# V loads placed between the blocks of P x, P x kept as a ring of two blocks, and convolution taps moved in VectorE's order

### Which function is being tuned?

```python
proj = x @ w_in                                  # -> q1q2 | k1k2 | v | glu columns
p = softmax(q1 k1 * scale + bias) - lam * softmax(q2 k2 * scale + bias)   # 8 heads, causal
attn = rms_norm(p @ v, subln_g) * (1 - lambda_init)
h = a * sigmoid(gate)                            # glu columns
h = causal_depthwise_conv31(h) + conv_b
conv = silu(layer_norm(h))
x = layer_norm(alpha * x + concat(attn, conv) @ w_out)
# PEER: 8 heads, product keys, 16 experts of 16384 per head
e, g = top16(product_scores(x @ wq, keys)), softmax(scores)
x = layer_norm(alpha * x + sum_k g_k * gelu(x . u_table[e_k]) * v_table[e_k])
```

### What was edited?

The eight V loads are no longer behind the four X loads. Two of them come behind each of the second and third X pair, four behind the last: `XOXVVXVVXVVVV`. `value_part` makes such a pair of V loads cover both column halves of the four k tiles that one X pair has made. `pxT` is a ring of 8 tiles in place of 16, and the 16 KB set free are two more raw slots (`VALUE_ROOMS`) for loads up to V's end. All heads' results add up in one PSUM bank, which two matmuls with a zero operand clear first. The tokens (`x_own`) and the parameters of both norms (`gb1`, `gb2`) are issued by ScalarE between the tiles of P x. Part 4 of `x_rest` is issued in front of unit G 20 in place of K 6. On VectorE the taps are dealt out anew: 15 taps of half 0 behind K 7 (7 there and 8 behind K 9 before), `glu_value` and `query_blocks` with them, and the convolution's norm begins earlier; `conv_sums` stand one unit earlier in TensorE's list; VectorE in place of ScalarE copies the last two heads' keys (`keep_late_keys`).

```diff
@@ -65,12 +65,17 @@
+VALUE_ROOMS = 2
...
-LOADS = ("KGGGGG" * 2 + "KGG" + "GQ" * 4 + "K" + "QQKQQKKK" + "O" * 5 + "XOXXX"
-         + "V" * 8 + "OO" + "A" * 8 + "W" * 16)
+LOADS = ("KGGGGG" * 2 + "KGG" + "GQ" * 4 + "K" + "QQKQQKKK" + "O" * 5 + "XOXVVXVVXVVVVOO" + "A" * 8 + "W" * 16)
...
+def value_part(n):
+    return n // 2 % 2, n // 4 * 2 + n % 2
@@ -101,7 +106,8 @@
-PV_BANKS = (6, 7, 0, 1)
+PX_KEPT = 8
+PV_BANK = 7
@@ -110,6 +116,7 @@
+LAST_REST = ("G", 20)
@@ -141,7 +148,7 @@
-           + [at("O", 0)] + [at("O", 3)] * 3 + [at("O", 7), at("V", KT - 1)])
+           + [at("O", 0)] + [at("O", 3)] * 3 + [at("O", 7), at("V", KT - 1)] + [at("K", 14)] * VALUE_ROOMS)
@@ -150,7 +157,8 @@
-        slots.append(min(range(ROOMS), key=lambda s: free[s]))
+        rooms = ROOMS + (VALUE_ROOMS if 2 * l + 1 <= at("V", KT - 1) else 0)
+        slots.append(min(range(rooms), key=lambda s: free[s]))
@@ -257,20 +265,23 @@
-    pxT, PX, PX_END = place("pxT", [P, KT, HEADS * OWN], F32, ACTT + KEY_SLOTS * SLOT_BYTES)
+    PX = ACTT + (KEY_SLOTS + VALUE_ROOMS) * SLOT_BYTES
+    pxT = place("pxT", [P, PX_KEPT, HEADS * OWN], F32, PX)[0]
...
-             + [MISC, KT_AT, KT_AT + SLOT_BYTES, QBLK, EX, PX])
+             + [MISC, KT_AT, KT_AT + SLOT_BYTES, QBLK, EX, PX]
+             + [ACTT + (KEY_SLOTS + n) * SLOT_BYTES for n in range(VALUE_ROOMS)])
...
-    x1, e_ = place("x1", [P, D], F32, HI)[0::2]
-    x1T, e_ = place("x1T", [P, KT, OWN], F32, e_)[0::2]
-    gb2, e_ = place("gb2", [P, 2, HALF], F32, e_)[0::2]
-    assert e_ <= HI_END
-    keysT, LATER = place("keysT", [P, 2 * PH, NK], F32, PX + SLOT_BYTES)[0::2]
+    x1T = place("x1T", [P, KT, OWN], F32, HI)[0]
+    x1 = place("x1", [P, D], F32, HI + 2 * UK * CB * 4)[0]
+    gb2, e_ = place("gb2", [P, 2, HALF], F32, HI + 4 * UK * CB * 4)[0::2]
+    assert e_ <= HI_END and wide_before(at("X", 2)) % HI_SLOTS == 2 and wide_before(at("X", 4)) % HI_SLOTS == 4
+    keysT = place("keysT", [P, 2 * PH, NK], F32, PX + SLOT_BYTES)[0]
+    LATER = ACTT + KEY_SLOTS * SLOT_BYTES
@@ -335,7 +346,7 @@
-        kT_ok = sem("kT_ok")
+        kT_ok, kT_late = sem("kT_ok"), sem("kT_late")
@@ -431,9 +442,14 @@
+            def load_rest(i):
+                if i < len(PARTS) - 1:
+                    load_x(i, x_rest, x_restT, rest_in)
...
-                window_parts(u, lambda i: load_x(i, x_tail, x_tailT, tail_in),
-                             lambda i: load_x(i, x_rest, x_restT, rest_in))
+                window_parts(u, lambda i: load_x(i, x_tail, x_tailT, tail_in), load_rest)
+                if unit(u) == LAST_REST:
+                    load_x(len(PARTS) - 1, x_rest, x_restT, rest_in)
@@ -443,9 +459,6 @@
-            sp.wait_ge(unit_used, UNITS)
-            sp.dma_start(gb2[:, :, :], gb_second).then_inc(gb2_in, 16)
@@ -665,13 +678,15 @@
-                nc.scalar.activation(pxT[:, n, :], psum[:, PX_BANKS[n % len(PX_BANKS)], :], ACT.Copy).then_inc(px_ok, 1)
+                if n >= PX_KEPT:
+                    act.wait_ge(unit_used, at("V", 4 * (b - 2) + 3) + 1)
+                nc.scalar.activation(pxT[:, n % PX_KEPT, :], psum[:, PX_BANKS[n % len(PX_BANKS)], :], ACT.Copy).then_inc(px_ok, 1)
...
-                    nc.scalar.activation(sq_junk[:, i, :], psum[:, PV_BANKS[i], 0:P], ACT.Square,
+                    nc.scalar.activation(sq_junk[:, i, :], psum[:, PV_BANK, i * P:(i + 1) * P], ACT.Square,
@@ -683,12 +698,17 @@
-                act.wait_ge(unit_used, at("V", 0))
+                act.wait_ge(unit_used, at("X", 3) + 1)
...
+            def load_last_norm():
+                act.wait_ge(unit_used, at("X", 5) + 1)
+                act.dma_start(gb2[:, :, :], gb_second).then_inc(gb2_in, 16)
...
-                act.wait_ge(unit_used, at("V", 0))
+                act.wait_ge(unit_used, at("X", 7) + 1)
@@ -779,11 +799,10 @@
             then("K", 15, keep_map, 3)
+            then("K", 15, conv_mean)
             then("K", 15, exps, 5)
+            then("K", 15, conv_squares)
             then("X", 1, keep_map, 4)
-            then("X", 1, conv_mean)
-            then("X", 1, conv_squares)
-            then("X", 1, keep_keys, 15, range(6, 8))
             then("X", 1, conv_deviation)
@@ -792,9 +811,12 @@
             for n in range(KT):
-                then("X", 5 if n < 4 else 7, keep_px, n)
-            then("V", 0, load_residual)
-            then("V", 0, load_first_norm)
+                then("X", min(n // 4 * 2 + 3, 7), keep_px, n)
+                if n == 7:
+                    then("X", 7, load_residual)
+                if n == 11:
+                    then("X", 7, load_last_norm)
+            then("X", 7, load_first_norm)
             then("V", 15, head_squares)
@@ -915,6 +937,11 @@
+                if b == 0 and r == 0:
+                    pe.wait_ge(alpha_ok, 1)
+                    for half in range(2):
+                        nc.tensor.matmul(psum[half * OWN:(half + 1) * OWN, PV_BANK, :], alpha_id[:, OWN:P], pad_s[0:OWN, :],
+                                         start=True, stop=False)
@@ -922,9 +949,9 @@
-                        last = nc.tensor.matmul(psum[c % 2 * OWN:(c % 2 + 1) * OWN, PV_BANKS[h // 2], 0:P],
-                                                pxT[:, kt, h * OWN:(h + 1) * OWN], w[:, kk, c * P:(c + 1) * P],
-                                                start=(kt == 0), stop=(kt == KT - 1))
+                        last = nc.tensor.matmul(psum[c % 2 * OWN:(c % 2 + 1) * OWN, PV_BANK, h // 2 * P:(h // 2 + 1) * P],
+                                                pxT[:, kt % PX_KEPT, h * OWN:(h + 1) * OWN], w[:, kk, c * P:(c + 1) * P],
+                                                start=False, stop=(kt == KT - 1 and h >= HEADS - 2))
@@ -976,7 +1003,10 @@
-                pe.wait_ge(kT_ok, h + 1)
+                if h < 6:
+                    pe.wait_ge(kT_ok, h + 1)
+                else:
+                    pe.wait_ge(kT_late, h - 5)
@@ -1048,10 +1078,10 @@
             then("K", 13, logits, 5)
+            then("K", 13, conv_sums, 0)
             then("K", 14, turn_maps, 4)
-            then("K", 14, conv_sums, 0)
+            then("K", 14, conv_sums, 1)
             then("K", 15, turn_maps, 5)
-            then("K", 15, conv_sums, 1)
             then("K", 15, logits, 6)
@@ -1088,7 +1118,7 @@
-                    value_unit(u, n // BLOCK_UNITS, n % BLOCK_UNITS)
+                    value_unit(u, *value_part(n))
@@ -1277,13 +1307,18 @@
+            def keep_late_keys():
+                dve.wait_ge(unit_used, at("K", 15) + 1)
+                for h in (6, 7):
+                    nc.vector.tensor_copy(kT[:, h, :], psum[:, K_BANKS[h % 4], :]).then_inc(kT_late, 1)
...
-                    nc.vector.tensor_tensor(a3[:, i:i + 2, :], psum[:, PV_BANKS[i]:PV_BANKS[i] + 2, 0:P],
+                    nc.vector.tensor_tensor(a3[:, i:i + 2, :], psum[:, PV_BANK, i * P:(i + 2) * P].rearrange("p (h c) -> p h c", c=P),
@@ -1434,39 +1469,39 @@
             then("G", 31, conv_taps, 0, 12, 16)
-            then("K", 7, conv_taps, 0, 16, 23)
-            then("K", 9, conv_taps, 0, 23, 31)
-            then("K", 9, glu_value, 1)
-            then("K", 9, query_blocks, 0)
-            then("K", 9, conv_taps, 1, 0, 2)
+            then("K", 7, conv_taps, 0, 16, 31)
+            then("K", 7, glu_value, 1)
+            then("K", 7, conv_taps, 1, 0, 4)
+            then("K", 7, query_blocks, 0)
+            then("K", 9, conv_taps, 1, 4, 7)
             then("K", 11, softmax_start, 0)
-            then("K", 11, conv_taps, 1, 2, 8)
+            then("K", 11, conv_taps, 1, 7, 12)
             then("K", 11, map_weights, 0)
             then("K", 11, softmax_start, 1)
-            then("K", 11, conv_taps, 1, 8, 14)
+            then("K", 11, conv_taps, 1, 12, 18)
             then("K", 13, query_blocks, 1)
             then("K", 13, map_weights, 1)
             then("K", 13, map_low, 0)
             then("K", 13, softmax_start, 2)
-            then("K", 13, conv_taps, 1, 14, 19)
+            then("K", 13, conv_taps, 1, 18, 23)
             then("K", 13, map_weights, 2)
             then("K", 13, map_low, 1)
             then("K", 13, softmax_start, 3)
-            then("K", 15, conv_taps, 1, 19, 24)
+            then("K", 15, conv_taps, 1, 23, 27)
             then("K", 15, map_weights, 3)
             then("K", 15, map_low, 2)
             then("K", 15, softmax_start, 4)
-            then("K", 15, conv_taps, 1, 24, 30)
+            then("K", 15, conv_taps, 1, 27, 31)
+            then("K", 15, conv_sum)
             then("K", 15, map_weights, 4)
             then("K", 15, map_low, 3)
             then("K", 15, softmax_start, 5)
-            then("K", 15, conv_taps, 1, 30, 31)
-            then("K", 15, conv_sum)
+            then("K", 15, conv_centre)
             then("K", 15, map_weights, 5)
-            then("K", 15, map_low, 4)
-            then("K", 15, conv_centre)
             then("K", 15, conv_square_sum)
-            then("K", 15, conv_scale)
+            then("X", 1, map_low, 4)
```

(8 more changed lines are left out.)

### Where does the old version spend its time?

How to read it: one execution, slowest core, us unless ns; L and a number is a source line. 1 busy time by engine, 2 the same in 40 slices (tenths; PEclk the granted TensorE clock), 3 DMA queues, 4 the chain that set the end, 5 groups by cost and what they waited for, 6 DMA issues and landing times.

```text
span 741.6 us, 6068 instructions; the slowest of 8 cores (732.6 to 741.6 us)
## 1 busy us (share of the span) xinstructions
PE 542.6 (73%) x2174; PEld 269.9 (36%) x2174; DVE 372.9 (50%) x672; ACT 142.7 (19%) x252; POOL 205.1 (28%) x276
## 2 busy tenths in 40 slices
PE   7999979899799999985876545554555555455554
PEld 6677646578268863532221111111111111111112
DVE  3668883997440002454375753844444444444443
ACT  4566343422542111120101010100000000000001
POOL 1001960483000000126225253343333333323301
PEclk9999989999899988886675585557655575666577
DMA  8999897469697399999999999999999999999993
GB/s 246 328 330 309 265 342 239 118 213 287 230 315 271 129 283 342 341 346 340 323 344 342 342 341 325 343 340 341 345 330 333 344 342 333 336 336 343 342 329 131
DMA packets 33518, 225.44 MB, mean 304 GB/s; under 512 B 3912, under 2 KB 4936, under 8 KB 7120
## 3 DMA queue, kind: packets, MB, share of 16 engines
q0 software_dynamic: 18432, 134.23, 53.1%
q1 hardware_dynamic: 12912, 85.20, 34.7%
q10 hardware_dynamic: 2144, 5.62, 3.5%
HBM read 224.49 MB, written 0.54 MB: 303 GB/s over the span
## 4 chain that ended last, share of the span: by engine, by line
DMA 48%; PE 36%; DVE 6%; issue 6%; ACT 2%; POOL 1%; POOLq 0%; DVEq 0%; ACTq 0%
DMA raw<-peer_u,idx 40%; PE psum L881 7%; PE psum L845 7%; PE psum L907 6%; PE psum L858 5%; DMA raw<-weights 4%; DMA raw<-peer_v,idx 3%; PE psum L871 3%; PE psum L1003 2%; PE psum L925 2%; POOL raw L521 1%; DVE junk L1410 1%; PE psum L980 1%; PE psum L990 1%; DVE raw_low L1136 1%
## 5 line engine op out<-in xcount | busy, mean ns | idle before, releaser
L1105 PE MATMUL psum<-raw,spread 128*64 128x512 f32 x512 | 206.1, 952 | 158.3 <-DMA raw<-peer_v,idx 134.8
L1410 DVE SCALAR_TENSOR_TENSOR junk<-raw,x 128x2048 f32<-128x2048 f32 x64 | 146.7, 2292 | 177.5 <-DMA raw<-peer_u,idx 177.5
L1105 PEld LDWEIGHTS psum<-raw,spread 128*64 128x64 f32 x512 | 50.2, 193 | 313.4 <-DVE spread L1419 177.8
L521 POOL DMA_INDIRECT raw<-peer_u,idx x64 | 61.3, 957 | 252.1 <-DVE junk L1410 221.4
L1136 DVE TENSOR_TENSOR raw_low<-raw,hi 128x1024 fp32r<-128x1024 f32 x56 | 69.7, 1283 | 45.1 <-ACT hi L578 45.0
L822 ACT ACTIVATE gelu<-dots 128x1 f32<-128x1 f32 x64 | 12.6, 202 | 345.7 <-DVE junk L1410 345.7
L521 POOL DMA_INDIRECT raw<-peer_v,idx x64 | 70.5, 1101 | 19.5 <-issue 19.2
L578 ACT ACTIVATE hi<-raw 128x1024 fp32r<-128x1024 f32 x56 | 56.8, 1055 | 45.3 <-DMA raw<-weights 36.6
L845 PE MATMUL psum<-actT,hi 128*128 128x512 f32 x128 | 43.3, 421 | 8.7 <-DVE raw_low L1136 5.1
L858 PE MATMUL psum<-actT,hi 128*128 128x512 f32 x128 | 41.9, 409 | 0.3 <-DVE raw_low L1136 0.3
L871 PE MATMUL psum<-hi,actT 128*94 128x512 f32 x128 | 40.0, 393 | 1.0 <-DVE raw_low L1136 1.0
(11 more groups left out here) (180 smaller groups left out, 604.0 us busy)
## 6 DMA issues: line engine op xcount, KB each, us to landing
raw<-weights SPq DMA_DIRECT2D x71, 1024.0 KB, 14.4
raw<-x_loads SPq DMA_DIRECT2D x4, 1024.0 KB, 11.0
x_rest<-x_restT SPq DMA_DIRECT2D x3, 832.0 KB, 16.9
bias_t<-bias_rows ACTq DMA_DIRECT2D x16, 128.0 KB, 7.0
raw<-weights SPq DMA_DIRECT2D x2, 512.0 KB, 8.8
gb<-gb_first ACTq DMA_DIRECT2D x1, 1024.0 KB, 19.3
keysT<-keys_t ACTq DMA_DIRECT2D x1, 1024.0 KB, 10.8
raw<-peer_u,idx POOLq DMA_INDIRECT x64, 22.2
```

Source lines behind the costliest of these rows:

```text
L521: nc.gpsimd.indirect_dma_start(row_buffer(slots[s]), None, table[0], bass.IndirectOffsetOnAxis(idx[:, j:j + 1], 0)).then_inc(arrived[s], 16)
L1105: last = nc.tensor.matmul(psum[h * OWN:(h + 1) * OWN, ACC[b], :], spread[:, j % SPREADS, :], row_buffer(v_slots[j % len(v_slots)])[:, (2 * ...
L1410: nc.vector.scalar_tensor_tensor(junk[:, j % 2, :], row_buffer(u_slots[s]), 1.0, x1[:, :], ALU.mult, ALU.mult, accum_out=dots[:, j:j + 1]) ...
```

### How long did it take before?

| | |
|---|---|
| median of 3 runs | 743.79 us (743.36 to 768.36) |
| the profiled execution | 743.36 us |
| its span on the slowest core (core 0) | 741.6 us |
| spans of the other cores | 732.6 to 740.8 us |
| TensorE, VectorE, ScalarE, GpSimd busy | 73%, 50%, 19%, 28% of the span |
| moved by DMA | 225.44 MB, mean 304 GB/s |

### Faster or slower?

Faster: a run takes 3.0% less time than it did.

The changed kernel takes 0.970 of the time before (95% interval 0.962 to 0.978): 722.9 and 722.1 us against 743.4, 743.8 and 748.0. The profiled execution took 722.9 us, its span is 721.0 us, again on core 0; the forecast was 724.

The account below looks back on a forecast made before the run. Bound: DMA transfers without pause from the last X unit's end, the experts' limit close behind. Transfers 3.6 + 17.1 + 1.1 = 21.8 us, experts allow core 0 19.5: 741.6 - 19.5 = 722.1, plus 2.2 gives 724 us; range 716 to 735.

Parts of the forecast that it names:

- (a): TensorE at unit K 6: shorter wait for its low part 1.2 us, higher clock 1.9, together 3.1; ends 0 and 5.0.
- (b): First logits' wait for `qblk`: 12 more taps, `glu_value` and `query_blocks` go into VectorE's idle time; gain 2.0 us, worst 0.
- (c): TensorE's wait for the convolution's norm: new lists finish the norm while K 15 runs; gain 5.1 us.
- (d): TensorE entries after the norm's wait, slow by the clock: 12.9 us in place of 14.8, gain 1.9.
- V between the X pairs: Ahead of the last X unit: 8 V units 7.7 us plus clearing 0.8, costing 8.5 us.
- The bytes behind it: Loads behind the last X unit: 18 MiB in place of 23.5, 17.1 us less, plus 1.1 from half-wide transfers.
- Transfers' side: DMA gain to the end: 3.6 + 17.1 + 1.1 = 21.8 us.
- Experts' side: First head's experts, which later gathers need: 11.3 us earlier; with 8.2 in hand core 0 can gain 19.5.
- (1): Rival: norm not ready, TensorE waits 4.8 us at first `conv_sums` for GpSimd's last tap; 731 us, chance 0.13.
- (2): Rival: accumulating all heads in one bank slows V units, at worst twice 0.96 us; 740 us, chance 0.06.
- (3): Rival: A 12 and A 14 still load behind the last X unit, 6.2 us lost; 731 us, chance 0.06.
- (4): Rival: TensorE's clock at 0.81 from K 6 to the end of V; 756 us, chance 0.05.

Follow-up runs that it names:

- e1_lists_only: Kernel before with only the new engine lists, late keys on VectorE and earlier `x_rest`; V and slots stay: 731.9 us, 0.986.
- e2_v_only: Changed kernel with the engine lists and `x_rest` place of before, V between the X pairs kept: 732.1 us, 0.986.
- e8_3mib_more: Changed kernel loading the last norm's parameters three more times, 3 MiB more: 738.7 us in each of two executions.
- e6_after_again: Changed kernel unaltered, run again as reference beside other runs: median 729.6 us, 0.972 of the kernel before.
- e5_experts_13us: Changed kernel with 56 unused matmuls in front of the first scores: 0.989, three executions between 736.1 and 745.3 us.
- e7_low_first_k6: Changed kernel with half 1's taps and `query_blocks` behind K 9's low part, four taps from before K 6's low part behind K 7's: 0.970.
- e11_vector_all_taps: `e7_low_first_k6` with VectorE taking all four channel tiles of each tap and GpSimd none: 721.0 us, 0.969.
- e12_low_first_k6_again: The kernel of `e7_low_first_k6` unaltered, run again: 721.0 us, 0.970.

### Why was the prediction right, step by step?

*What bounds the kernel.* Right: the end follows the last X unit and the bytes behind it. 710.09 + 11 = 721.1 against a span of 721.0.

*Two of the ends* do not come out of the prediction's own rows: the upper one of (a) would be 2.5 + 1.9 = 4.4 us in place of 5.0, and the lower one of TensorE's sum 5.1 + 1.9 / 2 = 6.05 in place of 5. The forecast of 724 does not use them; the 717 of its spread does, and would be 0.6 higher.

*(a) K 6* was put at 3.1 us and (b) the wait for `qblk` at 2.0, together 5.1; measured up to the first logits 132.54 - 129.71 = 2.8. K 6 itself gained more than priced: its wait fell by 2.2 us, its clock stayed at 1.00 in 105 to 110 where the earlier trace rows has 0.51, and the next unit ends 4.6 us earlier (115.8 in place of 120.4). *(b) is the step that failed*, at -1.8 in place of +2.0, below its own worst end of 0. The mistake is in the sentence that puts 12 taps at 2 x 0.27 us into VectorE's 11.87 us of idle time. The row of 0.27 is a tap's addition that ran while GpSimd stood still (in the kernel before from 106.6 to 131.3 on core 0); beside GpSimd it is 0.385 on the mean, and that was to be seen in the trace of before too, where the instructions of VectorE's taps start at 99.20, 99.57 and 99.97. VectorE, then GpSimd, core 0 of the kernel before:

```profile
99.20 0.45 DVE L1206 TENSOR_TENSOR conv_pr<-conv_in,pars 128x192 f32<-128x192 f32 x1
99.57 0.48 DVE L1216 TENSOR_TENSOR conv_y<-conv_pr,conv_y 128x192 f32<-128x192 f32 x1
...
131.27 0.29 POOL L508 TENSOR_TENSOR conv_pr<-conv_in,pars 128x64 f32<-128x64 f32 x1 [24.68 <-DVE conv_in L1188]
```

And the idle time was not free any more once TensorE came 4.6 us earlier. The wait for `qblk` did go; in its place came K 8's low part, which stands behind `query_blocks` in the same list: 2.74 us, and with it 1.2 GHz for the first matmuls there: 1.22 us for two that take 0.73 at the higher level, with a granted clock of 0.51 from 122.5 to 125.5.
The Trainium skill (SBUF — State Buffer, Who interferes with whom) says that a VectorE instruction with two inputs in SBUF contends with a GpSimd instruction that reads SBUF. The traces agree: these additions and products follow each other 0.385 us apart beside GpSimd's taps, and 0.27 us apart with GpSimd silent.

*(c) the norm* 5.1, measured 192.11 - 185.13 = 7.0 against 184.46 - 182.39 = 2.1: 4.9. *(d) the clock behind it* 1.9, measured 14.8 against 12.3: 2.5. The first P x matmul comes 10.2 us earlier, predicted 12.1.

*V between the X pairs* 8.5, measured 1.01 for the clearing and 2 x 3.64 for eight units: 8.3. The X pairs themselves grew by 33.3 - 32.9 = 0.4. So the last X unit ends 1.4 us earlier, predicted 3.6.

*The bytes behind it* 17.1 + 1.1 = 18.2, measured 477.8 - 458.6 = 19.2 on core 0 and 18.5 on the mean of all cores; in the two half kernels it is there with the new V and absent without. This main term is shown, by `e1_lists_only`, `e2_v_only` and `e8_3mib_more`.

*Transfers' side* 21.8, measured 730.65 - 710.09 = 20.6. *Experts' side* 11.3 earlier, measured 17.0: the prediction let core 0 keep its 0.81 of the earlier trace rows behind V, and in this execution it had 1.00. So the experts were not the bound on core 0 (710.09 - 310.50 = 399.6, 4.6 in hand), and the dip that was forecast at 300 to 320 is not there (DMA share 1.00). That 20.6 and 19.5 lie so close is luck: the transfers' gain was smaller than forecast, and the bound that was to cut it did not bind. On the second chip the bound was there: cores 0 and 1 of `e6_after_again` had 0.81 again, their experts at 315.4 and 316.5, a DMA share of 0.87 and 0.92 in 300 to 320 (0.97 to 1.00 on the six others), and their last gathers 400.5 and 400.3 us behind the experts, as long as in `e5_experts_13us`.

*The rivals.* (1) No wait at a `conv_sums`: GpSimd's last tap starts at 166.16 on core 0, 5.75 us earlier than before, about the 5.1 that the prediction let it move. But `e7_low_first_k6` meets this wait. (2) A V unit takes 3.64 / 4 = 0.91 us in one bank, 0.96 before. (3) The last two A loads go out at 238.65 and behind it, ahead of 251.49. (4) The clock is 1.00 on every one of the eight cores of the changed kernel from 198 to 262, with TensorE busy for all of that time.

### What carries over to other kernels?

Where transfers run without a pause to the end, count the bytes that stand behind the last wait of the load queue: a MiB was worth 3.0 us here (9.1 us for 3 MiB). Price an instruction from a row in which its neighbours do what they will do after the move: a VectorE addition beside a working GpSimd cost 1.4 times the one alone. A queue's idle time is no store to be filled once; if the engine that it feeds comes earlier, the idle time shrinks by as much, and the next operand in the same list is the next wait. A rival that did not come true is still there: it was GpSimd's last tap that TensorE waited for as soon as it came earlier.

### What had not been expected of the hardware

The level of 0.81 came to pairs of cores here, not to whole dies. Windows of two cores of one die in `e6_after_again`, core 0 and core 2, the same work in both (core 1 is as core 0, core 3 as core 2):

```profile
280.00:300.00 20.00, 20.00 (x114) 12.34 (x112) 9.42 (x13) 3.14 (x7) 3.17 (x2) 0.81 1.00 336
...
280.00:300.00 20.00, 19.09 (x124) 11.07 (x120) 9.36 (x13) 3.38 (x8) 3.17 (x2) 1.00 1.01 344
```

In the kernel before it was cores 0 and 1 as well, in `e11_vector_all_taps` six cores were at 0.82 to 0.83 over 260 to 300 and cores 2 and 3 at 1.00, in the changed kernel's first profile none was lowered. In `e6_after_again` the experts of the two cores come at 315.4 and 316.5, those of the others at 309.2 to 312.0, so this decides which limit holds. Where the Trainium skill (TensorE: Matmul & The Clock Gate, Part 1) has a limit on current that takes the whole die to 13/16, these traces show the same level on two of its four cores.

A wait of one length may or may not bring TensorE to 1.2 GHz. K 6 in `e6_after_again`, cores 0 and 1; the first two matmuls take 0.74 us at the higher level and 1.22 at the lower:

```profile
105.76 0.74 PE L867 MATMUL psum<-actT,hi 128*128 128x512 f32 x2 [2.57 <-DVE raw_low L1166]
...
106.36 1.22 PE L867 MATMUL psum<-actT,hi 128*128 128x512 f32 x2 [2.56 <-DVE raw_low L1166]
```

So the prediction's comparison of core 7 with core 0 told less than it seemed to: behind the waits of 0.3 to 1.4 us in `e12_low_first_k6_again` no core's first matmuls at K 6 or K 8 took 1.22 us, behind 2.6 us in `e6_after_again` those of cores 1 and 6 did and those of cores 0 and 2 did not.
